# Two modulation rows moved into the output product, and an expert loop written out with nine weight buffers

## The edit

Rows 10 and 11 are made inside the output product: row 10 after its first tile and its broadcast after the first half of the second, row 11 after the second tile and its broadcast after the first half of the third. They use PSUM pair 2 (pair 0 and banks 2 and 5 before). The four transfers of their weights keep their order, and the two bias rows are fetched ahead of them. The expert stage has nine raw buffers of 1 MB: the three of the stages before (`raw`) and six more, where it had three more and those three, so the first pieces go into `raw`. The first three pieces are issued between the stores of the residual tiles, and four to seven, eight and nine follow at fixed places. The loops over the experts on five engines are written out. (SyncE's own loop is in `epiece`, which now takes the piece's number.)

```diff
-        NRE = 6
-        eraw = [part(0, 2048), part(2048, 2048), part(4096, 2048)] + raw
+        NRE, NP = 9, 12 * NE
+        eraw = raw + [arena[:, o_vso:o_vso + 2048], part(0, 2048), part(2048, 2048), part(4096, 2048), part(8192, 2048), part(10240, 2048)]
...
         for q in range(NT):
             STEPS.append(("ot", q, 0))
+            if q in (1, 2):
+                STEPS.append(("g2", 9 + q))
             if q == 4:
                 STEPS.append(("hT", 3))
             STEPS.append(("ot", q, 1))
+            if q in (0, 1):
+                STEPS.append(("mod", 10 + q))
...
-        STEPS += [("rt", 2), ("rt", 3), ("hT", 4), ("aff", 0), ("h2e", 4), ("mod", 10), ("rt", 4), ("g2", 10), ("aff", 1), ("eh",),
-                  ("mod", 11), ("top",)]
+        STEPS += [("rt", 2), ("rt", 3), ("hT", 4), ("aff", 0), ("h2e", 4), ("rt", 4), ("aff", 1), ("eh",), ("top",)]
...
-            for n in range(9, len(PIECES) - 1):
+            for n in range(9, len(PIECES)):
...
+                if n == RAWNO[("mod", 10, 0)]:
+                    sp.wait_ge(s_bias, 2)
+                    load_brow(10)
+                    load_brow(11)
                 load(n)
...
             for i in range(NT):
                 sp.wait_ge(s_x1, NT + i + 1)
                 sp.dma_start(y_tile[LAST[i]], x1[:, LAST[i], :]).then_inc(s_yrow, 16)
                 sp.wait_ge(s_xn2, i + 1)
                 sp.dma_start(xn_rows[LAST[i] * P:LAST[i] * P + P, :], xn2[i % 2]).then_inc(s_xrow[i % 2], 16)
+                if i == 1:
+                    sp.wait_ge(*used[("mod", 11, 1)])
+                if 1 <= i <= 3:
+                    epiece(i - 1)
+            epiece(3)
             sp.wait_ge(s_yrow, 16 * NT)
             sp.wait_ge(s_xn2, NT)
             sp.wait_ge(s_sq2, NT)
-            for n in range(8):
-                if n == NRE - NRAW:
-                    load(len(PIECES) - 1)
-                    sp.wait_ge(s_gath, 16)
-                    sp.wait_ge(s_lo, len(SPLITS))
-                    sp.wait_ge(*used[("mod", LATE[-1], 1)])
-                if n >= NRE:
-                    sp.wait_ge(s_el, n - NRE + 1)
-                epiece(wg if n < 4 else wu, 0, n % 4, n % NRE)
-            with sp.Fori(1, NE) as e:
-                for j in range(12):
...
+            for n in range(4, 7):
+                epiece(n)
+            filled(sp, ("logits", 1))
+            epiece(7)
+            filled(sp, ("affT", 1))
+            epiece(8)
+            for n in range(NRE, NP):
+                sp.wait_ge(s_el, n - NRE + 1)
+                epiece(n)
...
-            with pe.Fori(2, NE - 1) as e:
+            for e in range(2, NE - 1):
                 body(e)
...
             pe.wait_ge(s_gt, 5)
             turn_x(0)
-            pe.wait_ge(free[0], USE["modrow", 11][2])
-            pe.wait_ge(s_brow11, 16)
-            branch_gate(11, bank(5), brow11)
             pe.wait_ge(s_x0l, 1)
```

More of the change, by code:

```diff
@@ L481, in fused_step @@
             mod_pieces(j)
-        STEPS += [("rt", 2), ("rt", 3), ("hT", 4), ("aff", 0), ("h2e", 4), ("mod", 10), ("rt", 4), ("g2", 10), ("aff", 1), ("eh",),
-                  ("mod", 11), ("top",)]
+        STEPS += [("rt", 2), ("rt", 3), ("hT", 4), ("aff", 0), ("h2e", 4), ("rt", 4), ("aff", 1), ("eh",), ("top",)]
         def modpair(j):
-            return (0, 3, 1, 2)[j] if j < 4 else {5: 3, 6: 0, 7: 3, 8: 3, 9: 1, 10: 0, 11: 0}.get(j, 2)
+            return (0, 3, 1, 2)[j] if j < 4 else {5: 3, 6: 0, 7: 3, 8: 3, 9: 1}.get(j, 2)
         def colpair(j):
@@ L503, in fused_step @@
             elif k == "g2":
-                use(("g2", 10), 1)
+                use(st, 2)
             elif k == "modg":
@@ L564, in fused_step @@
                 use(("gi",), 3)
-        use(("g2", 11), 2)
         def filled(eng, key):
@@ L796, in _, with epiece @@
                     sp.dma_start(router, A["router_w"][0].rearrange("(k p) e -> p k e", p=P)).then_inc(s_x1in, 16)
-            sp.wait_ge(s_bias, 2)
-            load_brow(10)
-            load_brow(11)
+            wg, wu, wd = (A[n][0] for n in ("w_exp_gate", "w_exp_up", "w_exp_down"))
+            def epiece(n):
+                if n < 8:
+                    w, ex, k = (wg, wu)[n // 4], 0, n % 4
+                else:
+                    ex, j = (n - 8) // 12 + 1, (n - 8) % 12
+                    w, ex, k = (wg, ex, j) if j < 4 else (wu, ex, j - 4) if j < 8 else (wd, ex - 1, j - 8)
+                    if n >= NP - 4:
+                        w, ex, k = wd, NE - 1, n - (NP - 4)
+                src = w[ex, 2 * P * k:2 * P * k + 2 * P, :].rearrange("(k p) n -> p k n", p=P)
+                sp.dma_start(eraw[n % NRE].rearrange("p (k n) -> p k n", k=2), src).then_inc(s_er[n % NRE], 16)
             for i in range(NT):
@@ L891, in gather @@
                 pool.wait_ge(s_xgT, e)
-                g.tensor_copy(icur[0:CAP, 0:1], iT[0:CAP, bass.ds(e, 1)]).then_inc(s_icp, 1)
+                g.tensor_copy(icur[0:CAP, 0:1], iT[0:CAP, e:e + 1]).then_inc(s_icp, 1)
                 pool.wait_ge(s_icp, e)
@@ L897, in scatter @@
             def scatter(e):
-                g.tensor_copy(iscat[0:CAP_LAT, 0:1], iS[0:CAP_LAT, bass.ds(e, 1)]).then_inc(s_icq, 1)
-                g.tensor_copy(iscatc[0:CAP_CTX, 0:1], iC[0:CAP_CTX, bass.ds(e, 1)]).then_inc(s_icq, 1)
+                g.tensor_copy(iscat[0:CAP_LAT, 0:1], iS[0:CAP_LAT, e:e + 1]).then_inc(s_icq, 1)
+                g.tensor_copy(iscatc[0:CAP_CTX, 0:1], iC[0:CAP_CTX, e:e + 1]).then_inc(s_icq, 1)
                 pool.wait_ge(s_icq, 2 * e + 2)
@@ L912, in _ @@
             pool.wait_ge(s_gt, 5)
-            with pool.Fori(2, NE - 1) as e:
+            for e in range(2, NE - 1):
                 gather(e + 1)
@@ L974, in _ @@
                     act.wait_ge(s_mgl, 8)
-                    evac(G2s[0:CAP, 0:512], ("g2", 10), src=bank(2)[0:CAP, :])
+                    n0 = 512 * (st[1] - 10)
+                    evac(G2s[0:CAP, n0:n0 + 512], st, src=bank(5)[0:CAP, :])
                 elif k == "modr":
@@ L1164, in ehi_at @@
             def ehi_at(e, j):
-                act.wait_ge(s_er[(j + 2) % NRE], (e * 2 + (j - 4) // 6 + 1) * 16)
-                act.wait_ge(s_eu, e * 12 + (j - 7))
-                a.activation(EWh[j % NEW], eraw[(j + 2) % NRE], ACT.Copy).then_inc(s_eh, 1)
+                ehi_first(e * 12 + j - 4)
             for b, made, sig in ((0, s_x0f, s_x0h), (1, s_xgf, s_xgh)):
@@ L1171, in _ @@
                 a.activation(xh[:, 4 * b:4 * b + 4, :], xgt3[:, 4 * b:4 * b + 4, :], ACT.Copy).then_inc(sig, 1)
-            evac(G2s[0:CAP, 512:1024], ("g2", 11), src=bank(5)[0:CAP, :])
             for n in range(3, 8):
@@ L1179, in _ @@
             body(1)
-            with act.Fori(2, NE - 1) as e:
+            for e in range(2, NE - 1):
                 body(e)
@@ L1185, in _ @@
                     ahi(NE - 1)
-                act.wait_ge(s_er[n % NRE], 16 * (n // NRE + 1))
-                act.wait_ge(s_eu, n - 3)
-                a.activation(EWh[n % NEW], eraw[n % NRE], ACT.Copy).then_inc(s_eh, 1)
+                ehi_first(n)
         @block.vector
@@ L1689, in yout @@
             def yout(e, pr=2, first=False):
-                dve.wait_ge(s_eu, min(e * 12 + 20, 12 * NE) if isinstance(e, int) else e * 12 + 20)
+                dve.wait_ge(s_eu, min(e * 12 + 20, NP))
                 if not first:
                     dve.wait_ge(s_scat, 32 * e)
-                v.scalar_tensor_tensor(out=ye[0:CAP, :], in0=pair(pr)[0:CAP, :], scalar=gT[0:CAP, bass.ds(e, 1)], in1=G2[0:CAP, :],
+                v.scalar_tensor_tensor(out=ye[0:CAP, :], in0=pair(pr)[0:CAP, :], scalar=gT[0:CAP, e:e + 1], in1=G2[0:CAP, :],
                                        op0=ALU.mult, op1=ALU.mult).then_inc(s_y, 1)
@@ L1697, in body @@
                 for j in range(12):
-                    elo(j % NEW, e * 12 + (j - 3), (j + 2) % NRE)
+                    elo(j % NEW, e * 12 + (j - 3), (e * 12 + j - 4) % NRE)
                     if j == 1 and first:
@@ L1731, in _ @@
             body(2, second=True)
-            with dve.Fori(3, NE - 1) as e:
+            for e in range(3, NE - 1):
                 body(e)
@@ L1854, in _ @@
                 elif k == "g2":
-                    pe.wait_ge(free[0], USE["modrow", 10][2])
-                    pe.wait_ge(s_brow, 48)
-                    branch_gate(10, bank(2), brow)
+                    j = st[1]
+                    pe.wait_ge(free[2], USE["modrow", j][2])
+                    if j == 10:
+                        pe.wait_ge(s_brow, 48)
+                    else:
+                        pe.wait_ge(s_brow11, 16)
+                    branch_gate(j, bank(5), (brow, brow11)[j - 10])
                 elif k == "modg":
```

## The program it belongs to

```python
sh1, sc1, g1, sh2, sc2, g2 = jnp.split(mod, 6, axis=-1)     # mod = silu(cond) @ w_mod + b_mod
h = rms_norm(x, norm1_w) * (1.0 + sc1) + sh1
y, k, v, s_new = mixer(h, ...)          # ends with  merged @ w_out
x = x + g1 * y
h = rms_norm(x, norm2_w) * (1.0 + sc2) + sh2
x = x + g2 * ec_moe(h, ...)

def ec_moe(h, router_w, w_gate, w_up, w_down):
    aff = softmax(h @ router_w)
    gate, idx = lax.top_k(swapaxes(aff, 1, 2), cap)          # each expert picks its tokens
    xg = take_along_axis(h, idx)
    a = silu(xg @ w_gate) * (xg @ w_up)
    y = (a @ w_down) * gate
    return zeros_like(h).at[idx].add(y)
```

## Where the time went without the edit

| | |
|---|---|
| time, median of 3 | 1310.39 us (1310.35 to 1311.23) |
| the profiled execution | 1311.84 us, span 1310.0 us |
| TensorE busy | 1204.4 us, 92% of the span |
| VectorE busy | 996.1 us, 76% |
| ScalarE busy | 727.3 us, 56% |
| share of the chain that ended last | TensorE 47%, VectorE 4%, DMA 1%, ScalarE 1% |
| bytes moved | 296.06 MB, mean 226 GB/s |

### Its profile

The page is one execution under the profiler, slowest core; times in us unless marked ns, Lnnn a source line. Parts: engine busy times, 40 slices in busy tenths (PEclk is TensorE's granted clock), DMA queues, the critical chain, the costliest instruction groups (busy, mean ns, idle before and its releaser), DMA issues.

```text
span 1310.0 us, 18207 instructions
## 1 busy us (share of the span) xinstructions
PE 1204.4 (92%) x6845; PEld 918.0 (70%) x6845; DVE 996.1 (76%) x972; ACT 727.3 (56%) x769; POOL 341.8 (26%) x192
## 2 busy tenths in 40 slices
PE   5789999999998978779899699999999999999995
PEld 3567888888987867769777266666666666666663
DVE  2777425565278787878956889999999999999993
ACT  3313225555457758463312377777777777777771
POOL 1022000111000010100001002555666665655322
PEclk7889999999999989789998599999999999999998
DMA  8620521111331222144634599999999999999991
GB/s 311 239 76 27 200 97 50 61 42 59 96 114 57 71 90 97 53 174 163 205 139 173 201 401 401 392 392 388 385 389 390 381 390 390 385 392 378 394 365 33
DMA packets 111858, 296.06 MB, mean 226 GB/s; under 512 B 7092, under 2 KB 33076, under 8 KB 111800
## 3 DMA queue, kind: packets, MB, share of 16 engines
q1 hardware_dynamic: 108280, 284.25, 57.9%
q0 software_dynamic: 3520, 11.01, 3.6%
HBM read 278.47 MB, written 16.78 MB: 225 GB/s over the span
## 4 chain that ended last, share of the span: by engine, by line
PE 47%; DVE 4%; DMA 1%; ACT 1%; issue 0%; POOL 0%; DVEq 0%; ACTq 0%; POOLq 0%
PE ps L1748 15%; PE ps L1749 15%; PE ps L1750 15%; PE ps L2073 1%; PE ps L2089 1%; DVE arena L1337 1%; DVE arena L1379 0%; PE ps L2035 0%; DVE arena L1378 0%; DVE arena L1381 0%; DMA arena<-in_w_out_dram 0%; DVE w_lo L1213 0%; DMA arena<-xn_rows,arena 0%; ACT w_hi L938 0%; PE ps L2048 0%
## 5 line engine op out<-in xcount | busy, mean ns | idle before, releaser
L1748 PE MATMUL ps<-w_hi,act_hi 128*80 128x512 f32 (+1 forms) x856 | 342.2, 400 | 13.8 <-DVE w_lo L1213 4.9
L1667 DVE TENSOR_TENSOR w_lo<-arena,w_hi 128x2048 fp32r<-128x2048 f32 x144 | 325.5, 2286 | 22.9 <-ACT w_hi L1167 17.6
L1749 PE MATMUL ps<-w_lo,act_hi 128*80 128x512 f32 (+1 forms) x856 | 338.1, 395 | 0.0
L1750 PE MATMUL ps<-w_hi,act_lo 128*80 128x512 f32 (+1 forms) x856 | 337.2, 394 | 0.0
L1167 ACT ACTIVATE w_hi<-arena 128x2048 fp32r<-128x2048 f32 x135 | 258.5, 1918 | 93.9 <-PE ps L1750 93.7
L1748 PEld LDWEIGHTS ps<-w_hi,act_hi 128*80 128x80 f32 (+1 forms) x856 | 139.4, 163 | 79.3 <-issue 6.6
L1748 PE MATMUL ps<-act_hi,w_hi 128*128 128x320 f32 x576 | 184.4, 320 | 5.5 <-DVE w_lo L1213 2.8
L1750 PEld LDWEIGHTS ps<-w_hi,act_lo 128*80 128x80 f32 (+1 forms) x856 | 139.2, 163 | 59.6 <-issue 0.9
L1750 PE MATMUL ps<-act_hi,w_lo 128*128 128x320 f32 x576 | 179.2, 311 | 0.0
L1749 PE MATMUL ps<-act_lo,w_hi 128*128 128x320 f32 x576 | 179.2, 311 | 0.0
L1749 PEld LDWEIGHTS ps<-w_lo,act_hi 128*80 128x80 f32 (+1 forms) x856 | 139.6, 163 | 55.4 <-issue 1.1
(11 more groups left out here) (223 smaller groups left out, 1704.3 us busy)
## 6 DMA issues: line engine op xcount, KB each, us to landing
arena<-in_w_exp_gate_dram SPq DMA_DIRECT2D x64, 1024.0 KB, 9.0
arena<-in_w_exp_up_dram SPq DMA_DIRECT2D x64, 1024.0 KB, 10.9
arena<-in_w_exp_down_dram SPq DMA_DIRECT2D x64, 1024.0 KB, 7.8
arena<-in_w_mod_dram SPq DMA_DIRECT2D x23, 1024.0 KB, 5.2
arena<-in_w_in_dram SPq DMA_DIRECT2D x18, 1024.0 KB, 6.5
arena<-in_w_in_dram SPq DMA_DIRECT2D x12, 512.0 KB, 5.3
gl_raw<-arena SPq DMA_DIRECT2D x32, 160.0 KB, 1.8
arena<-gl_raw SPq DMA_DIRECT2D x8, 640.0 KB, 10.2
```

What stands on the lines that cost most here:

```text
L1667: v.tensor_tensor(EWl[sl], eraw[slot], EWh[sl].bitcast(F32), ALU.subtract).then_inc(s_el, 1)
L1748: t.matmul(out, sh, mh, start=start, stop=False)
L1749: t.matmul(out, sh, ml, start=False, stop=False)
L1750: return t.matmul(out, sl, mh, start=False, stop=stop)
```

## A guess before measuring

The prediction took TensorE to bound the output product and expert stage, and VectorE's rounds the top-k. Its terms, +7.3 - 0.1 + 0.3 = +7.5 us, gave 1317.9 us, range 1312.5 to 1321.5.

## Timing with the edit

The kernel now needs 0.54% more time.

| | before | after |
|---|---|---|
| time, median | 1310.37 us (6 runs) | 1317.41 us (6 runs) |
| range of the runs | 1309.19 to 1312.56 | 1315.31 to 1319.78 |
| span of the profiled execution | 1310.0 us | 1315.9 us |
| TensorE busy | 1204.4 us | 1201.2 us |
| VectorE busy | 996.1 us | 996.1 us |

The ratio after to before is 1.0054, with a 95% interval of 1.0041 to 1.0066: the change makes the kernel 7.0 us slower by the medians. All busy sums are nearly as they were; what moved is where TensorE's work stands.

The account below looks back on a forecast made before the run.

Parts of the forecast that it names:

- two rows of g2: Output product: rows 10 and 11, moved to where TensorE has 0.7 us to spare, delay everything later by 7.2 to 7.4 us.
- the sum: Whole kernel: moved rows +7.3, removed broadcast -0.1, lower clock +0.3, together +7.5 us, giving 1317.9 us.
- The broadcast that left the start of the expert stage: Ahead of the first expert matmul: VectorE releases that matmul, so taking the second broadcast away gains about 0.1 us.
- Nine buffers and the written-out loops: Expert stage: TensorE never waits for a transfer there, so these have nothing to shorten.
- The clock term: Start of the expert stage: TensorE idles before the first pieces, which may run longer at lower clock; 0.3 us, at most 2.
- The two terms that add time: Moved rows in the output product, +7.3 us, and first expert pieces longer at the lower clock, +0.3 us.

## Afterwards

### Why the prediction was right

The forecast was +7.5 us, and the medians rose by 7.0.

**The main cause: two rows of g2 were moved from a stretch in which TensorE waits into one in which it sets the pace.** In the output product it was busy for 29.29 of 30 us; under the top-k it was busy for 11.65 of 20. With only this move made in the kernel before, the time rose to 1316.7 us, 6.8 us of the 7.0 that the whole change costs (ratio 1.0049, 1.0031 to 1.0067). In the traces the way from the second half of the first output tile to the first top-k round grew by 8.1 us, in both pairs of profiles that have the same clock at its start (42.58 to 50.64 us, 41.01 to 49.12 us).

**The size of it was a little low.** The prediction put the two rows at 7.2 to 7.4 us, by halving a row's product as it ran at the low clock under the top-k and taking a pair of matmuls at full clock for its broadcast. The trace shows 1.94 us inserted by the product and 1.96 by the broadcast. What was left out is the slower start behind each: the first output matmul behind such an insertion takes 0.34 us until the next, not 0.23. With these, row 10 costs 4.1 us, and the two rows 8.1 where the sum had 7.3.

A product of eight matmuls is as cheap as a broadcast of two (1.93 us beside 1.02 + 1.08). Its matmuls come in four groups that write four different sets of 32 output rows. The Trainium skill, "TensorE: Matmul & The Clock Gate", section "Part 3: Packing small matmuls — row/col tiling", says that matmuls which leave most of the array unused can be placed on tiles of it and run at the same time. This trace agrees, by those two durations; no run here has the groups on the same rows.

**The broadcast that left the start of the expert stage gained nothing, as forecast.** It had stood directly ahead of the first expert matmul and ended as that began, which looks like a cause. The releaser in the trace was VectorE, which makes two low parts of weights first (4.49 us) and then the tokens' low part. From the first top-k round to the first expert matmul it took 29.56 us before and 29.56 us after. With this one broadcast moved away in the kernel before, the time stayed at 1309.8 us (ratio 1.0000, 0.9991 to 1.0009), and the weight load's wait of 1.58 us for VectorE became one of 3.48 us.

**Nine buffers and the written-out loops did nothing, as forecast, and the early transfers show no effect.** With nine buffers and written-out loops alone, and no expert transfer inside the output product, the time was 1310.9 us (ratio 1.0006, 0.9997 to 1.0015). From the first to the last transposes of hidden rows the expert stage took 506.8 us with the loop and six buffers, and 506.8 us written out with nine: TensorE was busy for 530.00 of 530 us in both. The transfers that the change starts inside the output product raised the DMA share there to 0.62, where it is 0.40 with the two rows moved alone; in pairs of profiles with the same clock the way to the top-k grew by as much with them (8.06 us) as without (8.11 us). The Trainium skill, "Runtime: NRT & Kernel Launch", section "Instruction fetch mechanics", says that a taken branch stalls the engine if its target is not in the two pages of instructions that are held, which is a reason to write loops out. Here no such stall shows, since the two forms take equally long; no run here shows whether these loops' branches leave the pages held.

**The clock term was right in its sign, too small, and its reason did not hold by itself.** The prediction gave 0.3 us, at most 2, and no row for the size, for first pieces that run longer at the low clock once TensorE idles ahead of them. In the kernel after the matmuls got their full rate 5.15 us after the first one, against 3.08 us before, and the way to the second expert's transposes grew by 0.87 us (15.32 to 16.19). But with the second broadcast moved away in the kernel before, TensorE idled there as long (3.23 us, and 3.31 in the kernel after), and the full rate came after 3.46 us, which cost 0.07 us. With that broadcast put back in the kernel after it came after 4.26 us. The right sign is thus partly luck, and what sets this point stays open. The Trainium skill, "TensorE: Matmul & The Clock Gate", section "What's actually happening", says that the point of the change depends on where in a free-running window the first matmul falls. Over the six profiles it lay from 3.07 to 5.54 us after the first expert matmul; no run here tests that reason.

**What the sum did not have.** The two terms that add time were 8.1 and 0.9 us where the sum had 7.3 and 0.3, 1.4 us more in all. Two things go the other way in the profile after, which ends only 5.9 us later than the one before. It reached the second half of the first output tile 1.7 us earlier: this lies ahead of the moved matmuls, and over the six kernels that point lies between 672.3 and 674.7 us, in no order by kernel. And its last product with the last scaling took 13.83 us for 15.39. That is again the clock: after the short wait ahead of the last product (1.84 us in both) it was granted at 1.00 in the profile after and at 0.57 in that before. The two profiles with both rows and both broadcasts moved had the full clock there and the other four had 0.57 to 0.63; whether that is the change or chance was not tried. That the forecast of +7.5 us came out so close to the measured +7.0 is in part luck: terms that were 1.4 us too low, and an end that was 1.6 us shorter and not in the sum, offset each other.

### What to carry to other kernels

Before work is moved, look at which engine sets the pace in the stretch that it leaves and in the one that it enters: here the matmuls of two rows were free while TensorE waited for VectorE, and cost their full 8 us in the output product. Work that ends just ahead of the next step need not be what that step waits for; the releaser decides, and a broadcast of 3.8 us (742.86 to 746.69 us before) could go or stay without a change in the time that the runs show. More buffers and longer straight code pay only where the busy engine has waits: in a stage with 530.00 of 530 us busy there are none.

### What was not expected of the hardware

A short piece of other work between the output product's matmuls costs more than itself: the first matmul behind a product or a broadcast took 0.34 us until the next, where 0.23 is the step. The first matmul behind the wait of some 2 us at the start of the first output tile's second half took 0.33 or 0.34 us too, in the four profiles with full clock there, so a switch between kinds of work is not shown to be the reason. And TensorE's granted clock differed between profiles in the first 4.5 us of that half, where all kernels have that same wait ahead of the same matmuls: 0.62 and 0.63 in two of them, 1.00 in four, which is worth 1.5 us of the stretch. Here are the windows of the kernel before and of the one with the buffers alone (columns as above):

```profile
674.48:678.98 4.50, 4.50 (x13) 0.62 0.72 233
```

```profile
673.38:677.88 4.50, 4.49 (x20) 1.00 0.71 232
```

While the clock is low a matmul follows the last every 0.43 us, at full clock every 0.23 us: effects of one or two microseconds in a single profile are to be compared only between profiles with the same clock there.
